# Heads from lightest to heaviest, with the gate z_a computed beside the last one

**Trace summary.** How to read it: one execution, slowest core, us unless ns; L and a number is a source line. 1 busy time by engine, 2 the same in 40 slices (tenths; PEclk the granted TensorE clock), 3 DMA queues, 4 the chain that set the end, 5 groups by cost and what they waited for, 6 DMA issues and landing times.

```text
span 1325.8 us, 27351 instructions; the slowest of 8 cores (1319.5 to 1325.8 us)
## 1 busy us (share of the span) xinstructions
PE 1233.2 (93%) x9886; PEld 682.6 (51%) x9886; DVE 565.3 (43%) x1041; ACT 711.5 (54%) x1131; POOL 133.4 (10%) x184
## 2 busy tenths in 40 slices
PE   3689999999999999999998979999999999999997
PEld 2364575575565566465473634444555444444443
DVE  5763224224223323423435467830347412233367
ACT  5767787777777777676664564333333211111144
POOL 1001001002001002001111150010000001101000
PEclk9899999999999999999999968999999999999999
DMA  9932000004000003000000090234244205265024
GB/s 251 293 90 34 1 2 2 1 2 49 1 2 2 2 1 39 12 1 2 1 2 1 2 125 4 32 44 53 33 107 85 49 1 64 64 128 64 1 80 175
DMA packets 64193, 63.05 MB, mean 48 GB/s; under 512 B 2880, under 2 KB 53440, under 8 KB 64064
## 3 DMA queue, kind: packets, MB, share of 16 engines
q0 software_dynamic: 49920, 25.17, 15.5%
q1 hardware_dynamic: 14144, 36.12, 8.4%
HBM read 78.06 MB, written 8.39 MB: 65 GB/s over the span
## 4 chain that ended last, share of the span: by engine, by line
PE 82%; ACT 6%; DVE 4%; issue 4%; DMA 2%; POOL 1%; SPq 1%; ACTq 0%; DVEq 0%; POOLq 0%
PE psall L618 29%; PE psall L560 13%; PE psall L521 13%; PE psall L527 9%; PE psall L544 9%; ACT sb_P L756 5%; PE psall L686 4%; PE psall L635 3%; DMA sb_xt<-x 2%; POOL sb_P L477 1%; DVE sb_KT L861 1%; PE psall L493 1%; SPq L406 1%; PE psall L661 1%; PE psall L651 1%
## 5 line engine op out<-in xcount | busy, mean ns | idle before, releaser
L756 ACT ACTIVATE sb_P<-psall,sb_bias 128x256 bf16<-128x256 f32 (+3 forms) x696 | 498.4, 748 | 206.7 <-PE psall L544 203.0
L560 PE MATMUL psall<-sb_V,sb_P 128*128 128x130 bf16 x3192 | 278.7, 223 | 41.0 <-ACT sb_P L756 23.6
L618 PE MATMUL psall<-sb_hT_own,sb_wh 128*128 128x512 bf16 x1280 | 294.5, 379 | 0.0
L560 PEld LDWEIGHTS psall<-sb_V,sb_P 128*128 128x128 bf16 x3192 | 207.9, 98 | 125.8 <-issue 84.7
L618 PEld LDWEIGHTS psall<-sb_hT_own,sb_wh 128*128 128x128 bf16 x1280 | 123.3, 98 | 139.9
L544 PE MATMUL psall<-sb_QT,sb_KT 64*128 64x512 bf16 (+3 forms) x1060 | 181.3, 340 | 0.8 <-ACT sb_V L721 0.8
L783 ACT ACTIVATE sb_tA<-psall 128x512 bf16<-128x512 f32 x96 | 57.3, 597 | 219.4 <-PE psall L618 219.3
L477 POOL TENSOR_TENSOR sb_P<-sb_P,sb_trim 128x256 bf16<-128x256 bf16 x128 | 90.2, 705 | 603.2 <-ACT sb_P L756 603.1
L864 DVE CAST sb_V<-psall 128x512 bf16<-128x512 f32 x58 | 40.1, 691 | 161.5 <-PE psall L527 161.5
L544 PEld LDWEIGHTS psall<-sb_QT,sb_KT 64*128 64x128 bf16 x1060 | 50.8, 93 | 89.2 <-issue 47.9
L861 DVE CAST sb_KT<-psall 128x512 bf16<-128x512 f32 x63 | 43.5, 690 | 111.1 <-PE psall L521 111.1
(11 more groups left out here) (119 smaller groups left out, 1009.5 us busy)
## 6 DMA issues: line engine op xcount, KB each, us to landing
sb_xt<-x SPq DMA_DIRECT2D x32, 512.0 KB, 14.1
sb_wh<-w_in POOLq DMA_DIRECT2D x24, 512.0 KB, 11.4
sb_o_n<-x SPq DMA_DIRECT2D x8, 512.0 KB, 10.4
sb_YA<-x SPq DMA_DIRECT2D x8, 512.0 KB, 10.9
out<-sb_o_n SPq DMA_DIRECT2D x16, 256.0 KB, 2.1
out<-sb_YA SPq DMA_DIRECT2D x16, 256.0 KB, 2.2
sb_wK<-w_in POOLq DMA_DIRECT2D x4, 512.0 KB, 8.4
sb_wQ<-w_in POOLq DMA_DIRECT2D x4, 512.0 KB, 12.7
```

The source lines that it names most:

```text
L560: mm = e.matmul(reg, lhsT=P[n % NP][:, m, i * 128:(i + 1) * 128], rhs=V[p % 2][:, NOWN * which + j, :], start=first, stop=False, skip_grou ...
L618: mm = e.matmul(bank(b), lhsT=wt[:, dc, c4 * 128:(c4 + 1) * 128], rhs=srcT[:, dc, tg * 512:(tg + 1) * 512], start=(dc == 0), stop=(dc == 7))
L756: ex = e.activation(out=P[n % NP][:, :, a:b], in_=S[:, :, a:b], func=AF.Exp, scale=0.125, bias=bias[:, col:col + 1])
```

**Old kernel.**

| what | us |
|---|---|
| median of 3 runs | 1325.62 |
| the profiled execution | 1326.86 |
| its span, slowest core | 1325.8 |
| TensorE matmuls busy | 1233.2 (93%) |
| ScalarE busy | 711.5 (54%) |
| VectorE busy | 565.3 (43%) |
| GpSimd busy | 133.4 (10%) |

**Task.**

```python
h = rms_norm(x, norm_g)
q, k, v, z_a, u, vb, z_b, g_a, g_b = split(h @ w_in)      # 1024 columns each
# branch A: causal differential attention, 8 heads, with ALiBi slopes
s = einsum(q, k) * 64**-0.5 - slope[h] * distance         # two maps per head
p = softmax(where(causal, s, -inf)); a = p[0] - lam * p[1]
o = rms_norm(a @ v) * (1 - lam_init)
y_a = o * silu(z_a)
# branch B: spatial gating over chunks of 128 positions
y_b = gelu(u) * (w_causal @ layer_norm(gelu(vb)) + b_s) * silu(z_b)
merged = sigmoid(g_a) * (y_a @ w_a) + sigmoid(g_b) * (y_b @ w_b)
y = rms_norm(x + merged @ w_out)
```

**Patch.** The order of the heads is turned round: head 0 first, head 7 last. `z_a` leaves the last part; its 32 tiles of 8 matmuls are spread over the 80 steps of head 7, again through bank 7. VectorE copies each tile to SBUF in float32, ScalarE takes tanh(z/2) of the copy, and VectorE forms (tanh + 1) * z; the missing factor of one half goes into the column `sgc`. The weights of `z_a` and `vb` are loaded during the steps of head 6, into the memory of `hT_oth`; so the projection of head 7 takes the tiles that read `hT_oth` first.

```diff
-HEADS = [7, 6, 5, 4, 3, 2, 1, 0]
+HEADS = [0, 1, 2, 3, 4, 5, 6, 7]
+NZ = 32
+LAST_UNITS = [4, 5, 6, 7] + list(range(16, 20)) + list(range(4)) + list(range(8, 16))
@@ quanta_of
-    if p + 1 == NH:
-        return [0] * len(steps)
+    total = 8 * NZ if p + 1 == NH else NQUANTA
@@ psum_uses
-    units += [("za",) + x for x in tiles()]
@@ pool_program
-                if p == NH - 1 and step_weights < 8:
+                if n > ZLOAD and step_weights < 8:
                     if step_weights == 0:
-                        e.wait_ge(s_proj, NPROJ * NH)
+                        e.wait_ge(s_proj, NPROJ * (NH - 1) + 8)
@@ pe_program
+            def za_quantum(k):
+                i, dc = divmod(k, 8)
+                half, tg, c4 = tiles()[i]
+                if dc == 0:
+                    if i == 0:
+                        e.wait_ge(s_pev, evicted(NH - 1, NPROJ - 1))
+                        e.wait_ge(s_wh[0], 32)
+                    else:
+                        e.wait_ge(s_zx, i)
+                    if i == 16:
+                        e.wait_ge(s_wh[1], 32)
+                mm = e.matmul(bank(7), lhsT=WB[half][:, dc, c4 * 128:(c4 + 1) * 128],
+                              rhs=hT_own[:, dc, tg * 512:(tg + 1) * 512], start=(dc == 0), stop=(dc == 7))
+                if dc == 7:
+                    mm.then_inc(s_za, 1)
@@ the steps
                 for k in quanta:
-                    quantum(p + 1, k)
+                    if p + 1 < NH:
+                        quantum(p + 1, k)
+                    else:
+                        za_quantum(k)
@@ the last part
-            for half, tg, c4 in tiles():
-                if tg == 0 and c4 == 0:
-                    e.wait_ge(s_wh[2 + half], 32)
-                channel_major(("za", half, tg, c4), WB[2 + half], hT_own, c4, tg)
@@ act_program
+            def za_tanh(k):
+                e.wait_ge(s_zx, k + 1)
+                if k:
+                    e.wait_ge(s_ze, k)
+                e.activation(out=zt, in_=tT[:, k % 2, :], func=AF.Tanh, scale=0.5).then_inc(s_zt, 1)
 ...
                 ex.then_inc(s_exp, 1)
+                for k in range(tiles_behind(n - 3), tiles_behind(n - 2)):
+                    za_tanh(k)
@@ dve_program
+            def za_copy(k):
+                e.wait_ge(s_za, k + 1)
+                if k >= 2:
+                    e.wait_ge(s_ze, k - 1)
+                e.tensor_copy(out=tT[:, k % 2, :], in_=bank(7)).then_inc(s_zx, 1)
+            def za_gate(k):
+                half, tg, c4 = tiles()[k]
+                e.wait_ge(s_zt, k + 1)
+                e.scalar_tensor_tensor(out=YA[:, half * 4 + c4, tg * 512:(tg + 1) * 512], in0=zt, scalar=1.0,
+                                       in1=tT[:, k % 2, :], op0=ALU.add, op1=ALU.mult).then_inc(s_ze, 1)
 ...
+                for k in range(tiles_behind(n - 4), tiles_behind(n - 3)):
+                    za_gate(k)
+                for k in range(tiles_behind(n - 1), tiles_behind(n)):
+                    za_copy(k)
```

More of the change, by code:

```diff
@@ L97, in quanta_of @@
         level = (low + high) / 2
-        if sum(max(0.0, (level + x) / 0.216) for x in want) < NQUANTA:
+        if sum(max(0.0, (level + x) / 0.216) for x in want) < total:
             low = level
@@ L105, in quanta_of @@
         n = min(int(owed + 0.5), 8 - done % 8)
-        done = min(NQUANTA, done + n)
+        done = min(total, done + n)
         owed -= n
         out.append(done)
-    out[-1] = NQUANTA
+    out[-1] = total
     return out
@@ L255, in build_nc @@
             WB = [sbuf(es2, "wh%d" % i, [128, 8, 512], BF16) for i in range(NWB)]
+            YA = sbuf(es2, "YA", [128, 8, NOWN * 128], BF16)
             Z = sbuf(es2, "Z", [128, NOWN, D], BF16)
-            YA = sbuf(es2, "YA", [128, 8, NOWN * 128], BF16)
             YB = sbuf(es2, "YB", [128, 8, NOWN * 128], BF16)
-            tA = [sbuf(es2, "tA%d" % i, [128, 512], BF16) for i in range(2)]
-            tB = [sbuf(es2, "tB%d" % i, [128, 512], BF16) for i in range(2)]
+            tT = sbuf(es2, "tT", [128, 2, 512], F32)
+        tA = [tT[:, 0, :].bitcast(BF16)[:, i * 512:(i + 1) * 512] for i in range(2)]
+        tB = [tT[:, 1, :].bitcast(BF16)[:, i * 512:(i + 1) * 512] for i in range(2)]
+        zt = junk[:].bitcast(F32)
         MT = Z[:].rearrange("p s d -> p (s d)").rearrange("p (c t) -> p c t", c=8)
@@ L310, in build_nc @@
         s_vbs = semaphore("s_vbs")
+        s_za = semaphore("s_za")
+        s_zx = semaphore("s_zx")
+        s_zt = semaphore("s_zt")
+        s_ze = semaphore("s_ze")
         s_on = semaphore("s_on")
@@ L340, in build_nc @@
         USE = psum_uses()
-        WSRC = [(w_in_d, C_VB), (w_in_d, C_VB + 512), (w_in_d, C_ZA), (w_in_d, C_ZA + 512),
+        WSRC = [(w_in_d, C_ZA), (w_in_d, C_ZA + 512), (w_in_d, C_VB), (w_in_d, C_VB + 512),
                 (w_in_d, C_U), (w_in_d, C_U + 512), (w_in_d, C_ZB), (w_in_d, C_ZB + 512),
@@ L346, in build_nc @@
                 (w_out_d, 0), (w_out_d, 512)]
-        LAST_OF = [("vb", hf, NOWN - 1) for hf in range(2)]
-        LAST_OF += [(job, half, 3, 3) for job in ("za", "u", "zb") for half in range(2)]
+        LAST_OF = [None, None] + [("vb", hf, NOWN - 1) for hf in range(2)]
+        LAST_OF += [(job, half, 3, 3) for job in ("u", "zb") for half in range(2)]
         LAST_OF += [("g", br, half, 3, 3) for br in range(2) for half in range(2)]
@@ L361, in build_nc @@
         FIRST_UNITS = first_units()
+        ZLOAD = min(n for n in range(FIRST[NH - 2], FIRST[NH - 1]) if DONE[n] >= 64)
         def evicted(p, u):
@@ L375, in emptied, with tiles_behind @@
             eng.wait_ge(s_empty[b], used + 1)
+        def tiles_behind(n):
+            return DONE[n] // 8 if n >= FIRST[NH - 1] else 0
         def gate_read(eng, a):
@@ L479, in pool_program @@
             for n in range(NWB, len(WSRC)):
-                full(e, LAST_OF[JOB_OF[n - NWB]])
+                if n < NWB + 2:
+                    e.wait_ge(s_za, 16 * (n - NWB + 1))
+                else:
+                    full(e, LAST_OF[JOB_OF[n - NWB]])
                 for ch in range(2):
@@ L511, in quantum @@
                     e.wait_ge(s_pev, evicted(p, u) - 1)
+                if p == NH - 1:
+                    u = LAST_UNITS[u]
                 w0 = HEADS[p] % 2 * 128
@@ L538, in qk @@
                 elif n == FIRST[p]:
-                    e.wait_ge(s_pev, evicted(p, 11))
+                    e.wait_ge(s_pev, evicted(p, 15 if p == NH - 1 else 11))
                 if n >= 2:
@@ L612, in ready @@
                     e.wait_ge(s_oc[b - 4], 4 * NH)
+                elif b == 7:
+                    e.wait_ge(s_zx, NZ)
                 return b
@@ L622, in pe_program @@
             e.wait_ge(s_exp, NSTEPS)
-            e.wait_ge(s_pev, evicted(NH - 1, NPROJ - 1))
             e.wait_ge(s_wsb, 1)
@@ L630, in pe_program @@
             for hf in range(2):
-                e.wait_ge(s_wh[hf], 32)
+                e.wait_ge(s_wh[2 + hf], 32)
                 for s in range(NOWN):
@@ L634, in pe_program @@
                     for dc in range(8):
-                        mm = e.matmul(bank(b), lhsT=hT_own[:, dc, s * 128:(s + 1) * 128], rhs=WB[hf][:, dc, :],
+                        mm = e.matmul(bank(b), lhsT=hT_own[:, dc, s * 128:(s + 1) * 128], rhs=WB[2 + hf][:, dc, :],
                                       start=(dc == 0), stop=(dc == 7))
                     mm.then_inc(s_full[b], 1)
-            for half, tg, c4 in tiles():
-                if tg == 0 and c4 == 0:
-                    e.wait_ge(s_wh[2 + half], 32)
-                channel_major(("za", half, tg, c4), WB[2 + half], hT_own, c4, tg)
             for n, (half, tg, c4) in enumerate(tiles()):
@@ L758, in act_program @@
                 ex.then_inc(s_exp, 1)
+                for k in range(tiles_behind(n - 3), tiles_behind(n - 2)):
+                    za_tanh(k)
+            for k in range(tiles_behind(NSTEPS - 3), NZ):
+                za_tanh(k)
             for hf in range(2):
@@ L769, in act_program @@
             e.wait_ge(s_rs, 1)
[L770 to L775, removed]
+            for half, tg, c4 in tiles():
+                b, used = USE[("u", half, tg, c4)]
+                e.wait_ge(s_full[b], used + 1)
+                e.activation(out=YB[:, half * 4 + c4, tg * 512:(tg + 1) * 512], in_=bank(b),
+                             func=AF.Gelu_apprx_tanh).then_inc(s_empty[b], 1)
+            e.wait_ge(s_ze, NZ)
             a = 0
@@ L782, in act_program @@
                     gate_read(e, a - 2)
-                e.activation(out=tA[a % 2][:], in_=bank(b), func=func).then_inc(s_empty[b], 1)
+                e.activation(out=tA[a % 2], in_=bank(b), func=func).then_inc(s_empty[b], 1)
                 a += 1
@@ L934, in dve_program @@
             e.wait_ge(s_sgc, 16)
-            then_next(e.tensor_scalar(out=sgc[:], in0=sgc[:], scalar1=1.0 - LAM_INIT, scalar2=None, op0=ALU.mult))
+            then_next(e.tensor_scalar(out=sgc[:], in0=sgc[:], scalar1=0.5 * (1.0 - LAM_INIT), scalar2=None,
```

(21 more changed lines are left out.)

**Forecast.** TensorE was taken to bound the kernel before and after, except under head 0 running alone. Gains of 22 and 2 us, less 7 and 1 us given back, made -16 us: 1310 us, from 1300 to 1322.

**Effect.** The edit hardly moved the run time (+0.46%).

The kernel with the change took 1332.18 us (median of 5 runs), beside 1325.92 us for the kernel before on the same chip: ratio 1.0046, 95% interval 1.0028 to 1.0064. It is slightly slower; 1310 us was forecast. In some runs of either kernel one half of the chip ran at a lower clock throughout; the comparisons leave these out.

What follows compares the result with a forecast made beforehand.

Steps and rivals of the forecast that it cites:

- TensorE bounds both sides; in the last part it is never idle, so 55 us leave it, and about 2 us at half clock: Last part: z_a's 256 matmuls, about 55 us, move under head 7; about 2 us at half clock at its beginning are gained.
- The hole of head 0 gives 22 us: Head 0, running last and alone: near 16 us of full-speed work in 38 us, so about 22 us are gained.
- Given back: head 0 idles as head 1 did, 7 us with a clock dip: Head 0, now carrying a projection: idle about 10% of some 55 us plus a short clock dip, 7 us lost.
- The longer stage of head 7 lasts about 20 us longer and adds 1 us of idle: Head 7: 96 more portions make its stage about 20 us longer and add about 1 us of TensorE idle.
- ScalarE and VectorE have room for tanh, copy and gate: Beside head 7: ScalarE has room for 32 activations, 19 us; VectorE for copy and gate, about 0.7 us each.
- The way named for the slower side, 1332 us: Tanh delays exponentials, copy and gate hold the bank 1 us per tile, head 0's clock falls too: near 1332 us.

**Why the prediction was wrong.**

A gain of 16 us was forecast (1310 us, from 1300 to 1322); the kernel became 6 us slower (1332.18 beside 1325.92 us).

The main cause: the last part did not get shorter by the z_a products that left it. They were 55.3 us of matmuls, but the part fell by only 48.7 us (medians of the eight cores, 522.1 to 473.4), and by 45.6 us on the slowest core. TensorE, never idle there before, now waits twice for VectorE, 6.5 us in all, and runs at half clock at those waits, which costs 5.1 us more on the slowest core. VectorE read the two row-sum banks only after finishing head 7, and scaled Z before it touched the transposed tiles of branch A, which held banks too. With only its order at these two places changed, the last part took 464.9 us and the kernel 1321.3 us, ratio 0.9959 in place of 1.0046. That is about half of the 22 us between forecast and result.

The second cause: the idle time of TensorE that the change was to fill was in part only moved, and it was filled at a loss. Heads 0 and 7 together were to grow by 41 us (55 of z_a, less 22, plus 7 and 1) and grew by 49.0 (146.5 to 195.5). With the heads reordered and z_a left where it was, the kernel is slower by the ratio 1.0109, 14 us: head 0 grows from 40.0 to 65.1 us when it carries a projection, and head 7 falls only from 106.5 to 93.0 us when it carries none. Then z_a beside head 7 costs 37.4 us there (93.0 to 130.4) for 55.3 us of matmuls. Heads 1 to 6, counted as unchanged, took 3.3 us more.

Point by point:

- "TensorE bounds both sides; in the last part it is never idle, so 55 us leave it, and about 2 us at half clock." The step that failed most. It took the last part as TensorE's alone, although z_a had stood between VectorE's slow pieces and the banks that they hold. The sum gives 465 us. With VectorE's two pieces moved it was 464.9 us, so that the term itself was right; without it was 473.4 us, and 476.1 us on the slowest core, where two waits of 3.1 and 3.4 us and 10.2 us at half clock about account for the 11.2 us between them. As to the 2 us: the clock was at half in the first 2.7 us of this part, which is about 1.4 us of lost work. With the order alone the part began at full clock and still took 521.8 us, against 522.1, as TensorE waited 1.3 us for the row-sum banks.

```profile
804.10:806.80 2.70, 2.70 (x9) 1.01 (x8) 2.15 (x5) 0.00 (x0) 0.00 (x0) 0.51 0.00 0
```

- "The hole of head 0 gives 22 us." The stage at clock 0.56 is gone, but 22 us is probably too much. It takes busy time times clock, near 16 us, for head 0's work. The sum holds only if busy time doubles at half clock, and for head 0's own matmuls it did not: those with V took 299 ns each at clock 0.50 (head 0 of the kernel before, 769.5 to 804 us) and 222 ns at 1.00 (z_a beside head 0, 786 to 855 us), as these groups show (count, busy us, mean ns of one). So the work was probably more than the sum says, and the hole smaller; by how much is not shown.

```profile
L560 PE MATMUL psall<-sb_V,sb_P 128*128 128x130 bf16 x114 | 19.1, 299 | 8.1 <-POOL sb_P L477 5.4 <-ACT sb_P L756 1.2
...
L598 PE MATMUL psall<-sb_V,sb_P 128*128 128x130 bf16 x86 | 9.2, 222 | 0.5 <-ACT sb_P L801 0.5
```

- "Given back: head 0 idles as head 1 did, 7 us with a clock dip." Mis-sized. On the slowest core TensorE was busy 57.09 of 65.80 us there, so 8.7 us idle, with 5.2 us of waits for VectorE's copies out of bank 7 and 3.2 us for exponentials, and the clock of 0.97 took 1.7 to 2 us: between 10 and 11 us in all. Heads 1 to 6 grew mostly in head 3 (94.0 to 96.2 us) and head 1 (69.4 to 70.7 us). With the order alone they had grown by 2.1 of the 3.3 us, so it is the order that does most of it; by which wait is not shown.
- "The longer stage of head 7 lasts about 20 us longer and adds 1 us of idle." It took 23.7 us more on the slowest core (106.7 to 130.4). TensorE's idle time grew by about 2 us (6.0 to 8.0) and its busy time by 21.6 us (100.74 to 122.36) for 96 more portions (256 of z_a in place of 160 of a projection), which at 0.216 us would be 20.7 us.
- "ScalarE and VectorE have room for tanh, copy and gate." Right for the stage: 96.65 and 62.42 us busy in 130.4, and without tanh and gate it was just 0.9 us shorter. They were not free for all that: without them the kernel's ratio was 1.0005, not 1.0046, in part because VectorE then came sooner to the row sums of the last part.
- The way named for the slower side, 1332 us, hit the number but not the mechanism, which is luck. It had tanh delay the exponentials and the copies hold the bank, 1 us for each of 32 tiles; the stage that had both was 0.9 us longer than without tanh and gate, and TensorE waited 3.1 us there for the copies. Waits for copies become large only with fewer steps: z_a beside head 0 made 17.7 us of them, and that kernel was slower by the ratio 1.0141.

**What to carry to other kernels.**

When a stage of pure matmuls is taken out from between two others, ask which pieces of the other engines it was hiding, and in which order those engines release the PSUM banks: here 6.5 us of waits, with the clock dips at them, ate 11 us on the slowest core, and moving two pieces of VectorE's program gave them back. Time that is free beside a head was not filled in full: through one bank, 37.4 us of 55.3 us of tiles was still paid beside a head of 80 steps, and 63.7 us beside one of 38. Before turning an order round, price both ends: the stage that loses its partner gets a hole of its own.

**What the runs showed of the hardware.**

A short wait of TensorE in a stretch that is otherwise full can cost more than the wait, and not on every core. On the slowest core the granted clock was 0.50 for 3.4 us behind a wait of 3.07 us and for 6.8 us around one of 3.43 us, 5.1 us of lost work with 6.5 us of waiting. Six of the eight cores, with the same two waits, had one such dip of 3.4 us, some at the first wait and some at the second. In the kernel without those waits the clock was 1.00 in the same windows.

The matmuls with V, which stand between waits and other matmuls, did not take twice as long each at half clock: 299 ns at 0.50, 222 ns at 1.00, by a profile that models their ends. So busy shares at the two clocks cannot be compared as they stand. Alone, head 0 had a clock of 0.56 over 40 us with TensorE busy 77% of the time at that clock, and head 7 alone one of 0.95 over 93.2 us with TensorE busy 76%; the two equal shares do not mean equal work.
